# Dilated sample attention: values moving, masked probabilities stationary, results unnormalised, dot products of group g+1 ahead of the sums of g

**Profiler page.** The page is one execution under the profiler, slowest core; times in us unless marked ns, Lnnn a source line. Parts: engine busy times, 40 slices in busy tenths (PEclk is TensorE's granted clock), DMA queues, the critical chain, the costliest instruction groups (busy, mean ns, idle before and its releaser), DMA issues. The chain is left out here.

```text
span 4408.2 us, 59996 instructions
## 1 busy us (share of the span) xinstructions
PE 3628.5 (82%) x23826; PEld 3254.9 (74%) x23826; DVE 1635.3 (37%) x3163; ACT 918.0 (21%) x2181; POOL 1359.9 (31%) x1005
## 2 busy tenths in 40 slices
PE   3999883564189999999786689999975689999998
PEld 2999773454189999999785555665544589999997
DVE  4720053343533232322633344665643233232232
ACT  2001160021421010001112234554523121010012
POOL 2433111000153333334510023454420353433333
PEclk7999995566599999999897767999988899999999
DMA  3222237022314342331325301000022211111111
GB/s 126 89 92 90 86 104 268 21 62 58 123 51 150 93 144 83 121 104 60 119 84 185 70 15 29 16 15 15 1 99 97 75 38 40 49 43 50 44 45 58
DMA packets 311012, 342.62 MB, mean 78 GB/s; under 512 B 83808, under 2 KB 285376, under 8 KB 305236
## 3 DMA queue, kind: packets, MB, share of 16 engines
q1 hardware_dynamic: 285716, 200.48, 15.3%
q0 software_dynamic: 13648, 77.93, 5.0%
q10 hardware_dynamic: 11376, 60.45, 4.0%
HBM read 286.21 MB, written 106.92 MB: 89 GB/s over the span
## 5 line engine op out<-in xcount | busy, mean ns | idle before, releaser
L579 PE MATMUL ffn_ps<-ffn_x_hi,ffn_w_hi 128*128 128x384 f32 (+1 forms) x2112 | 687.4, 325 | 16.4 <-DVE ffn_x_lo L235 16.4
L579 PE MATMUL ffn_ps<-ffn_x_lo,ffn_w_hi 128*128 128x384 f32 (+1 forms) x2112 | 683.9, 324 | 0.0
L579 PE MATMUL ffn_ps<-ffn_x_hi,ffn_w_lo 128*128 128x384 f32 (+1 forms) x2112 | 682.7, 323 | 0.0
L424 POOL TENSOR_TENSOR ffn_w_hi<-ffn_w,ffn_zero 128x1024 fp32r<-128x1024 f32 (+2 forms) x152 | 253.8, 1670 | 910.8 <-PE ffn_ps L579 903.1
L2320 POOL TENSOR_TENSOR nsa_p_p<-nsa_p_p,nsa_p_w 128x63 f32<-128x63 f32 (+8 forms) x384 | 299.6, 808 | 513.4 <-DVE nsa_p_w L2276 502.1
L579 PEld LDWEIGHTS ffn_ps<-ffn_x_hi,ffn_w_hi 128*128 128x128 f32 x2112 | 398.2, 189 | 18.6 <-issue 18.6
L579 PEld LDWEIGHTS ffn_ps<-ffn_x_hi,ffn_w_lo 128*128 128x128 f32 x2112 | 398.4, 189 | 0.0
L579 PEld LDWEIGHTS ffn_ps<-ffn_x_lo,ffn_w_hi 128*128 128x128 f32 x2112 | 398.3, 189 | 0.0
L579 PE MATMUL ffn_ps<-ffn_h_hi,ffn_w_hi 128*128 128x384 f32 (+1 forms) x1056 | 344.7, 326 | 16.8 <-DVEq L649 16.8
L579 PE MATMUL ffn_ps<-ffn_h_lo,ffn_w_hi 128*128 128x384 f32 (+1 forms) x1056 | 343.4, 325 | 0.0
L579 PE MATMUL ffn_ps<-ffn_h_hi,ffn_w_lo 128*128 128x384 f32 (+1 forms) x1056 | 343.2, 325 | 0.0
(11 more groups left out here) (509 smaller groups left out, 6722.2 us busy)
## 6 DMA issues: line engine op xcount, KB each, us to landing
out<-in_cache_a_kv ACTq DMA_DIRECT2D x16, 2044.0 KB
ffn_w<-in_w_ffn_gate SPq DMA_DIRECT2D x44, 512.0 KB, 3.8
ffn_w<-in_w_ffn_up SPq DMA_DIRECT2D x44, 512.0 KB, 3.8
dil_s_kv<-in_cache_a_kv SPq DMA_DIRECT2D x16, 1024.0 KB, 37.2
dil_s_qb<-qk_ab POOLq DMA_DIRECT2D x24, 512.0 KB, 5.0
ffn_w<-in_w_ffn_down SPq DMA_DIRECT2D x32, 384.0 KB, 3.4
ffn_w<-in_w_ffn_down SPq DMA_DIRECT2D x32, 320.0 KB, 3.1
ab_in_w<-in_w_in_ab POOLq DMA_DIRECT2D x6, 1616.0 KB, 8.2
```

The source lines that it names most:

```text
L424: g.tensor_tensor(hi, raw, zero.to_broadcast([P, kc * P]), ALU.subtract)
L579: last = nc.tensor.matmul(bank(q)[:, 0:n], x[:, slot, k], y[:, k, c:c + n], start=(k == 0 and m == 0), stop=(k == kc - 1 and m == 2))
```

**Old kernel.**

- time, median of 3 runs: 4406.25 us (4404.23 to 4424.24)
- the profiled execution's own time: 4409.78 us
- its span in the profile: 4408.2 us
- busy: PE / PE weight load / DVE / ACT / POOL: 82% / 74% / 37% / 21% / 31%
- this stage, first DMA issue to last result copied: 657.5 to 851.8 us
- in it: the values' matmuls (L1574): 83.8 us busy, 768 records
- in it: multiply (L1526) and sum (L1528) of the dots: 29.4 us and 29.3 us, 24 each
- dots of group 0 / 1 / 2, start to end: 674.3 to 699.7 / 735.4 to 758.5 / 793.8 to 816.9 us
- DMA in 655 to 860 us: 32.27 MB; 316 to 422 GB/s from 660 to 722 us

**Task.**

```python
def dilated_sample(q, kx, vx, window, dil, n_buf):          # one group g of three: (128, 1), (512, 4), (2048, 16)
    T = q.shape[1]                                          # q: 8 sequences x 4 tokens x 4 heads x 64
    nback = window // dil                                   # 128 cached rows and the token's own
    idx = n_buf + np.arange(T)[:, None] - dil * np.arange(nback + 1)[None, :]
    valid = jnp.asarray(idx >= 0)[None, :, None, :]
    idc = np.clip(idx, 0, None)
    kg, vg = kx[:, idc], vx[:, idc]
    s = ein('bthd,btjhd->bthj', q, kg) * (q.shape[-1] ** -0.5)
    s = jnp.where(valid, s, -jnp.inf)
    m = jnp.max(s, axis=-1, keepdims=True)
    p = jnp.exp(s - m)
    l = jnp.sum(p, axis=-1, keepdims=True)
    o = ein('bthj,btjhd->bthd', p, vg) / l
    return o, (m + jnp.log(l))[..., 0]

def combine_groups(outs, lses):
    w = jax.nn.softmax(jnp.stack(lses, axis=0), axis=0)
    return jnp.sum(w[..., None] * jnp.stack(outs, axis=0), axis=0)
```

**Change tried.** In the sums over the rows the operands change places. The probabilities are written into a tile of zeros `pm`, so that for head h and token n there is a 128x32 block with one non-zero column; it is the stationary operand, and the values, 64 columns, move. The four heads write four different blocks of 32 output partitions, one after the other, and the 32 tokens of a head accumulate in its block. The result stands with tokens on partitions, so that the turn and the addition after it are gone; it is stored unnormalised, with l and the negative scaled maximum beside it in place of 1 and the weight with ln(l). VectorE computes the dots of group g+1 before it spreads the probabilities of group g; `S`, `s` and the PSUM tiles are doubled. The ring of queries has three buffers, and the loops over sequences are unrolled.

```diff
@@ -1443,7 +1443,7 @@
 
 
     SC = DA ** -0.5
-    RING = 4
+    RING = 3
     row = slice(SEQ, TOK)
     with ExitStack() as ctx:
         sb = lambda n, s: ctx.enter_context(nc.sbuf_tensor(f"{tag}_{n}", s, F32))
@@ -1454,18 +1454,18 @@
         prod = sb("prod", [P, DEC_T * HA, DA])
         new = sb("new", [NS, 3, GA, AW])
         nT = sb("nT", [DA, 2, HA, NS])
-        S = sb("S", [P, HA, DEC_B, DEC_T])
-        s, mk = sb("s", [P, P + NS]), sb("mk", [P, GA, P + NS])
-        mx, nm, l, rl, ll = (sb(n, [P, 1]) for n in ("mx", "nm", "l", "rl", "ll"))
-        pT, pnT = sb("pT", [P, P]), sb("pnT", [NS, P])
-        oT, o = sb("oT", [DA, P]), sb("o", [P, GA, DA + 2])
-        psN, psT, psA, psB = pb("psN", [P, 512]), pb("psT", [P, 2, 4, P]), pb("psA", [P, 512]), pb("psB", [P, 512])
-        psO, psO2, psR = pb("psO", [P, 512]), pb("psO2", [P, 512]), pb("psR", [P, 512])
+        S = sb("S", [P, 2, HA, DEC_B, DEC_T])
+        s, mk = sb("s", [P, 2, P + NS]), sb("mk", [P, GA, P + NS])
+        mx = sb("mx", [P, 1])
+        pm, pnT = sb("pm", [P, HA, NS, NS]), sb("pnT", [NS, 2, P])
+        mine = pm[:].rearrange("p h n m -> p h (n m)")[:, :, 0:NS * NS:NS + 1]
+        o = sb("o", [P, GA, DA + 2])
+        psN, psT, psA, psB, psO = pb("psN", [P, 512]), pb("psT", [P, 2, 512]), pb("psA", [P, 2, 512]), pb("psB", [P, 2, 512]), pb("psO", [P, 512])
         kv_loaded, q_loaded, new_loaded, mask_loaded = sem("kv_loaded", GA), sem("q_loaded", RING), sem("new_loaded"), sem("mask_loaded")
-        q_used, dots_done, n_turned, n_copied, s_turned, s_ready, max_ready, p_ready = (
-            sem(n) for n in ("q_used", "dots_done", "n_turned", "n_copied", "s_turned", "s_ready", "max_ready", "p_ready"))
-        p_turned, p_copied, o_summed, oT_ready, o_turned, o_ready, stored = (
-            sem(n) for n in ("p_turned", "p_copied", "o_summed", "oT_ready", "o_turned", "o_ready", "stored"))
+        q_used, dots_done, n_turned, n_copied, s_turned, max_ready, p_ready = (
+            sem(n) for n in ("q_used", "dots_done", "n_turned", "n_copied", "s_turned", "max_ready", "p_ready"))
+        p_turned, p_spread, new_spread, o_summed, o_ready, stored = (
+            sem(n) for n in ("p_turned", "p_spread", "new_spread", "o_summed", "o_ready", "stored"))
         with nc.Block() as block:
 
             @block.sync
@@ -1485,98 +1485,137 @@
 
             @block.gpsimd
             def _(pool):
-                for g in range(GA):
-                    with pool.Fori(0, DEC_B // RING) as i:
-                        for r in range(RING):
-                            b = i * RING + r
-                            pool.wait_ge(q_used, g * DEC_B + b + 1)
-                            pool.dma_start(qb[:, r], qk[bass.ds(SEQ + b * DEC_T, DEC_T), g * AW:(g + 1) * AW].unsqueeze(0)
-                                           .to_broadcast([P, DEC_T, AW])).then_inc(q_loaded[r], 16)
+                for e in range(GA * DEC_B):
+                    g, b, r = e // DEC_B, e % DEC_B, e % RING
+                    if e >= RING:
+                        pool.wait_ge(q_used, e - RING + 1)
+                    pool.dma_start(qb[:, r], qk[SEQ + b * DEC_T:SEQ + (b + 1) * DEC_T, g * AW:(g + 1) * AW].unsqueeze(0)
+                                   .to_broadcast([P, DEC_T, AW])).then_inc(q_loaded[r], 16)
 
             @block.scalar
             def _(act):
                 a = nc.scalar
-                for g in range(GA):
+
+                def new_heads(g):
                     act.wait_ge(n_turned, g + 1)
                     a.activation(nT[:].rearrange("p a h t -> p (a h t)"), psN[0:DA, 0:2 * HA * NS], ACT.Copy).then_inc(n_copied, 1)
+
+                new_heads(0)
+                for g in range(GA):
+                    if g + 1 < GA:
+                        act.wait_ge(s_turned, g + 1)
+                        new_heads(g + 1)
                     act.wait_ge(max_ready, g + 1)
-                    a.activation(s[:], s[:], ACT.Exp, scale=SC, bias=nm[:], accum_out=l[:])
+                    a.activation(s[:, g % 2], s[:, g % 2], ACT.Exp, scale=SC, bias=o[:, g, DA + 1:DA + 2], accum_out=o[:, g, DA:DA + 1])
                     a.drain().then_inc(p_ready, 1)
-                    a.activation(ll[:], l[:], ACT.Ln)
                     act.wait_ge(p_turned, g + 1)
-                    a.activation(pT[:], psT[:, 0, 0], ACT.Copy)
-                    a.activation(pnT[:], psT[0:NS, 0, 1], ACT.Copy)
-                    a.drain().then_inc(p_copied, 1)
+                    a.activation(pnT[:, g % 2], psT[0:NS, g % 2, P:2 * P], ACT.Copy).then_inc(new_spread, 1)
 
             @block.vector
             def _(dve):
                 v = nc.vector
-                dve.sem_inc(q_used, RING)
-                v.memset(o[:, :, DA:DA + 1], 1.0)
+
+                def dots(g):
+                    dve.wait_ge(kv_loaded[g], 16 * DEC_B)
+                    for b in range(DEC_B):
+                        e = g * DEC_B + b
+                        r = e % RING
+                        dve.wait_ge(q_loaded[r], 16 * (e // RING + 1))
+                        k = kv[g][:, b:b + 1, :, 0:AW].rearrange("p a t c -> p (a t) c")
+                        if g == 0:
+                            k = k.to_broadcast([P, DEC_T, AW])
+                        v.tensor_tensor(prod[:].rearrange("p (t h) d -> p t (h d)", t=DEC_T), qb[:, r], k, ALU.mult)
+                        v.drain().then_inc(q_used, 1)
+                        v.reduce_sum(S[:, g % 2, :, b, :].rearrange("p h t -> p t h"),
+                                     prod[:].rearrange("p (t h) d -> p t h d", t=DEC_T), AX.X)
+                        v.drain()
+                    v.drain().then_inc(dots_done, 1)
+
+                def maxima(g):
+                    x = s[:, g % 2]
+                    dve.wait_ge(s_turned, g + 1)
+                    v.tensor_tensor(x[:, 0:P], psA[:, g % 2, 0:P], mk[:, g, 0:P], ALU.add)
+                    v.tensor_tensor(x[:, P:P + NS], psB[:, g % 2, 0:NS], mk[:, g, P:P + NS], ALU.add)
+                    v.drain()
+                    v.reduce_max(mx[:], x, AX.X)
+                    v.drain()
+                    v.tensor_scalar_mul(o[:, g, DA + 1:DA + 2], mx[:], -SC).then_inc(max_ready, 1)
+
+                def spread(g):
+                    if g:
+                        dve.wait_ge(o_summed, g)
+                    dve.wait_ge(p_turned, g + 1)
+                    dve.wait_ge(new_spread, g + 1)
+                    v.tensor_copy(mine, psT[:, g % 2, 0:P].rearrange("p (h n) -> p h n", h=HA)).then_inc(p_spread, 1)
+
+                def result(g):
+                    dve.wait_ge(o_summed, g + 1)
+                    v.tensor_copy(o[:, g, 0:DA], psO[:, 0:DA]).then_inc(o_ready, 1)
+
+                v.memset(pm[:], 0.0)
                 dve.wait_ge(mask_loaded, 16)
+                dots(0)
+                maxima(0)
                 for g in range(GA):
-                    dve.wait_ge(kv_loaded[g], 16 * DEC_B)
-                    with dve.Fori(0, DEC_B // RING) as i:
-                        for r in range(RING):
-                            b = i * RING + r
-                            dve.wait_ge(q_loaded[r], 16 * (g * (DEC_B // RING) + i + 1))
-                            k = kv[g][:, bass.ds(b, 1), :, 0:AW].rearrange("p a t c -> p (a t) c")
-                            if g == 0:
-                                k = k.to_broadcast([P, DEC_T, AW])
-                            v.tensor_tensor(prod[:].rearrange("p (t h) d -> p t (h d)", t=DEC_T), qb[:, r], k, ALU.mult)
-                            v.drain().then_inc(q_used, 1)
-                            v.reduce_sum(S[:, :, bass.ds(b, 1), :].rearrange("p h a t -> p (a t) h"),
-                                         prod[:].rearrange("p (t h) d -> p t h d", t=DEC_T), AX.X)
-                            v.drain()
-                    v.drain().then_inc(dots_done, 1)
-                    dve.wait_ge(s_turned, g + 1)
-                    v.tensor_tensor(s[:, 0:P], psA[:, 0:P], mk[:, g, 0:P], ALU.add)
-                    v.tensor_tensor(s[:, P:P + NS], psB[:, 0:NS], mk[:, g, P:P + NS], ALU.add)
-                    v.drain()
-                    v.reduce_max(mx[:], s[:], AX.X)
-                    v.drain()
-                    v.tensor_scalar_mul(nm[:], mx[:], -SC).then_inc(max_ready, 1)
-                    dve.wait_ge(p_copied, g + 1)
-                    v.reciprocal(rl[:], l[:])
-                    v.tensor_tensor(o[:, g, DA + 1:DA + 2], nm[:], ll[:], ALU.subtract)
-                    dve.wait_ge(o_summed, g + 1)
-                    v.tensor_copy(oT[:], psO[0:DA, 0:P])
-                    v.drain()
-                    v.tensor_tensor(oT[:], psO2[0:DA, 0:P], oT[:], ALU.add).then_inc(oT_ready, 1)
-                    dve.wait_ge(o_turned, g + 1)
-                    v.tensor_scalar(o[:, g, 0:DA], psR[:, 0:DA], rl[:], None, ALU.mult)
-                    v.drain().then_inc(o_ready, 1)
+                    if g + 1 < GA:
```

(59 more changed lines are left out.)

**After the run.** New time over old: 0.9869, so faster.

The changed kernel took 4350.71 us (median of 4 runs, 4349.55 to 4362.99) against 4405.51 us of the kernel before (4 runs, 4404.23 to 4424.24): 54.8 us less, ratio 0.9869 with a 95% interval of 0.9845 to 0.9894. The profiled execution has a span of 4347.8 us against 4408.2.

The account below looks back on a forecast made before the run. The stage was taken as a chain of VectorE and TensorE in turns: sums save 63 us, order some 11, the ring gives back 10 to 15, about 66 us less. Forecast 4340 us, range 4324 to 4360.

Parts of the forecast that it names:

- 27 to 30 ns a record, a group's sums 8 us in place of 29: Sums over cached rows: four blocks overlap at half the clock, 256 records about 7.5 us; 63 us saved over three groups.
- a rise at up to 10 us more: Sums: if the clock rises and records take less, up to 10 us more is gained.
- The smaller ring gives back 10 to 15 us; dots of group 0 end near 705 and of group 1 near 735: Query loads in the dots: with three buffers a round of three takes 13 to 14 us in place of 8.6.
- The 12 us from issue to use: Query loads while the caches load: issued at 684.84, used at 697.07, so 12 us each.
- One term the forecast put at nothing: Dots of group 2: no change in length expected, from 744 to 767 us.
- The order takes some 11 us off the path, less what the ring costs: Groups 0 and 1: chain from dots to probabilities (about 4.5 us) and tail (1.5 us) leave the path.
- Nothing in the other stages changes: Stages outside the changed one: no change in their times, so the stage's saving of about 66 us reaches the whole kernel.
- The forecast way to the other side: Sums: matmuls in one bank don't overlap, load and moving columns add to 58 us a group, 4485 us; slower 0.03.

**Why the prediction was right, and where it was not.**

**The main cause.** The last result of the stage came 76.0 us earlier because the sums over the cached rows take 5.5 to 6 us a group in place of 29; VectorE's waits for them fell from 86.8 to 16.3 us. Two things do it. First, consecutive matmuls write different blocks of output partitions and overlap: with the loops exchanged so that each block's 32 matmuls stand in a row, the sums took 14 to 16 us a group and the stage 28.2 us more (131.3 us against 103.2). At the full clock that is 54 ns a record against 15.5, a factor of 3.5 for four blocks. In the old kernel, with the operands where they were and only the heads alternating between two blocks, 108 ns became 54 and the stage 42.8 us shorter. Second, with the operands exchanged (64 columns moving in place of one, 32 columns stationary in place of 64) TensorE's granted clock, 0.50 throughout the old stage, averages 0.86 to 1.00 over a group's sums even where each block's matmuls stand in a row, so that 29 us become 14 to 16 there. Which of the two widths makes the clock rise was not separated. The waits divide the 76 us: 42.2 us (86.8 to 44.6) come with the exchange of operands, 28.3 us (44.6 to 16.3) with the alternation. The shares hang on the sequence in which they are taken, for alternation alone took 42.9 us off the waits. The remaining 5.5 us are a difference (to the rounding): 12.5 us of chain and tail between dots and sums are gone and the first dots began 2.0 us earlier, but the dots themselves took 9.1 us more.

The Trainium skill, page "TensorEngine Tiling (Array Packing)", section "Key Properties", says that different tiles of the array load weights and multiply in parallel, and its section "Theoretical Speedup" gives up to 2 times for a dimension of 64 and up to 4 times for 32. The traces agree: 2.0 times for two blocks of 64, 3.5 times for four of 32.

**"27 to 30 ns a record, a group's sums 8 us in place of 29."** The mechanism was right, and so was the size for the clock that was assumed: with only the order of the groups put back, 197 records of the first group ran at a clock of 0.51 and took 28 ns each. In the changed kernel they took 22 ns (5.75 us by 256) in the first group, because the clock averaged 0.64 and 0.67 over the sums of the first two groups and was 1.00 in the middle of the third. The forecast took half the clock throughout and priced a rise at up to 10 us more. This term was 63 us in the forecast and 70.5 us in the trace. (The 25 ns read from a later stage with four blocks are not the plain quotient: 16 records in 0.65 us are 41 ns each, and 25 ns once the last record's own 0.27 us is taken off.)

**"The smaller ring gives back 10 to 15 us; dots of group 0 end near 705 and of group 1 near 735."** They ended at 701.3 and 733.6 us. The dots of group 0 took 28.9 us in place of 25.4 and those of group 1 30.7 in place of 23.1, together 11.1 us more, so the size was right. The 12 us from issue to use, taken as fixed, were 8.8 to 11.5 us in group 0, and 10.4 for its last two sets: VectorE took a new set of queries every 4.0 us, as the kernel before had at the end of its first group with four loads in flight. DMA moved 394 to 397 GB/s meanwhile, so while the caches load the supply of queries sets the pace. What the ring of three costs by itself is not shown, for a ring of four beside the other buffers of the changed kernel was not tried; in group 0, where the order of the dots is the same, the dots took 3.5 us more.

One term the forecast put at nothing: it kept 23 us for the dots of group 2, where nothing waits for queries. They took 21.0 us, one sequence every 2.64 us in place of 2.87; in the kernel before VectorE sat idle for 0.2 us before each multiply and each sum, waiting for nothing that the profile shows, and in the changed one for 0.1. The loops over sequences are unrolled in the changed kernel; that this is the reason was not tested.

**"The order takes some 11 us off the path, less what the ring costs."** Outside of dots and sums the stage spent 18.8 us before and 6.2 after, 12.5 less. But with the order of before put back it was 12.0 us: 6.8 of the 12.5 come from the turn, the addition and the copies that the exchange of operands made needless, and 5.7 from the order. And the order paid for these: group 1's dots could begin earlier, but they then ran while the caches were loading and took 30.7 us, against 25.0 with the order of before and the same ring. The stage took 108.4 us with the order of before, 5.2 us more; these are the sums' waits, 21.4 us against 16.3, where the clock rose later within the sums and TensorE paused for 1.72 us in the first group.

**"Nothing in the other stages changes."** This is the step that the result does not bear out, and it is why the sum came out 10 us too low (4340 against 4350.71) although the stage ended 9.5 us earlier than forecast (775.5 against 785). That the number fell into the range is in part luck, for the two errors have opposite signs. The code and the work of later stages did not change, but in that execution they took 15.6 us longer, 8.3 of them in the prompt's sparse attention, where the clock was 0.81 for 160 us in place of 0.87. The change was not shown to be the cause: run again later, the very same kernel had a stage of 102.9 us, the sparse attention in 705.4 us in place of 714.6, and was 92.2 us faster than the kernel before (ratio 0.9799, 0.9776 to 0.9822). In eight traces of seven kernels that stage of unchanged code took 698.8 to 715.2 us, in no order of when it began. A delay that put the end of the stage back to 851.1 us left the changed kernel 8.8 us faster than the kernel before (ratio 0.9982), not 15 us slower. So the stage's saving is firm at 74 us, and the whole kernel shows it as 55 us in one set of runs and 92 us in another (the chip of the first is not on record, so that chip and time can't be told apart).

The granted clock goes with that difference. Its mean over a run was 0.886 for the changed kernel in the first set and 0.889 in the second (medians), and 0.881 (the traced execution) and 0.877 for the kernel before. Among the 17 runs of the kernel before in the second set, the three at 0.879 took 4410.5 to 4416.2 us and the two at 0.874 took 4429.5 and 4433.5. By these rows 0.005 of clock is about 18 us, an estimate, so the shifts of 0.003 and 0.004 would make some 25 of the 37 us. Why the mean clock differs between runs is open, and in the second set the kernel before was not traced.

**The forecast way to the other side**, that matmuls accumulating in one bank don't overlap and the time is 4485 us, did not happen. (By its own terms, 50 us more in each of three groups, it comes to 4490.) Even all of one block in a row they took 54 ns at the full clock, no longer in clock cycles (130) than the one-column matmuls of before (108 ns at 1.2 GHz, 130 as well). Load and moving columns did not add up.

**What to carry to other kernels.**

Where many small matmuls follow each other, look at which output partitions neighbours write: at half the clock a row of records spaced 108 ns in one block became 54 ns by alternating two blocks and, with the operands exchanged, 28 ns by alternating four; at the full clock 54 ns became 15.5. Judge such a change by the length of its stage (here 103.2 and 102.9 us in two executions) and not by the whole time of one set of runs: its gain for the same pair of kernels differed by 37 us between two sets. And when a stage's work is moved earlier into the time in which large loads run, price its own small loads at the shared rate: the dots of one group went from 25.0 to 30.7 us that way.

**What the runs showed of the hardware.**

- TensorE's granted clock stayed at its lower level, 0.50 (1.2 GHz), in the sums with one moving column: in the kernel before over 29.30 us in which the engine counts as busy for 29.11, and again when two blocks alternated (0.50 over 13.80 us). With the operands exchanged it rose to the upper level (2.4 GHz) within the first group's sums. The Trainium skill, page "TensorE: Matmul & The Clock Gate", section "Part 1: The HAM clock gate", ties the full clock to how busy the array has been. The busy time that the profile counts did not tell it here, as this window of the kernel before shows:

```profile
704.00:733.30 29.30, 29.11 (x264) 28.73 (x264) 0.28 (x3) 0.02 (x1) 0.00 (x0) 0.50 0.72 290
```

- One moving column with 64 stationary and 64 moving columns with 32 stationary cost the same in one block, 130 clock cycles a record (108 ns at 1.2 GHz, 54 ns at 2.4 GHz). The Trainium skill, page "TensorEngine Tiling (Array Packing)", section "Instruction Overhead", says that a matmul with one column has the latency of one with sixty. The runs agree with the equality, though here the stationary width differed as well.
- In all four traces with the sums of the changed kernel in its own order, TensorE paused after the 141st record of the third group, for 1.46, 1.56, 1.56 and 1.74 us, and waited for nothing that the profile shows. With the order of before the pause (1.72 us) came in the first group, after 197 records.
- A memset of 128x4096 (3.47 us) followed by a drain on VectorE left 0.96 us idle before the next memset, where a multiply of 1.23 us with a drain left 0.12 in the changed kernel.
